# Biases made among the stick-breaking units, and another order at the end of each softmax tile

### What is the reference?

```python
def stick_breaking(q, k, v, q_pos, k_pos):
    z = jnp.einsum('bqhd,bkhd->bhqk', q, k).astype(jnp.float32) * (q.shape[-1] ** -0.5)
    past = k_pos[None, :] < q_pos[:, None]
    log_keep = jnp.where(past, jax.nn.log_sigmoid(-z), 0.0)
    after = lax.cumsum(log_keep, axis=3, reverse=True) - log_keep
    a = jnp.where(past, jnp.exp(jax.nn.log_sigmoid(z) + after), 0.0)
    return jnp.einsum('bhqk,bkhd->bqhd', a.astype(v.dtype), v)
```

```python
    return g[..., 0:1] * o_c + g[..., 1:2] * o_s + g[..., 2:3] * o_w
```

### What does the change do?

Prelude: `OH` is split. `OH1`, the larger part, lies in `small` (in the place of the later job buffers), `OH2` in the arena. The loads of the constants are issued first, the page table last. PE waits for the constants alone and then starts the units; the pieces of the prelude run at given steps of the loop over units: near strips at steps 2 and 4, position means at 6, nine lookups at each of the steps 7 to 14, the compressed keys at 9 and 13; DVE's parts at steps 2, 4, 7, 11, 14, 16, 18 and 20, ACT's at 10. They use banks 6 and 7. POOL starts without `bias_ready`; its eight gathers come four and four at tiles 6 and 7, in pairs, after `bias_ps`, because their buffers lie where `OH1` is.

Tile ends: DVE makes the weights before it waits for the last value product, then reads both halves of bank 6 and signals `o_read`, then bank 7 (`oc2_read`), and adds. PE's first value product of a tile waits for `o_read`, the transposes of the previous tile's result come at step 4 instead of 2 (after the last tile still at 2), the compressed scores wait for `oc2_read`, and their transposes for `oB_evac`. ACT's copy moves to step 4 as well.

```diff
         @block.sync
         def _(sy):
+            sy.dma_start(late, C_d[:, c_early:c_late]).then_inc(S2["c2_in"], 16)
+            sy.dma_start(OH2, OH_d[:, OH1W:]).then_inc(S2["oh2_in"], 16)
+            sy.dma_start(OH1, OH_d[:, 0:OH1W]).then_inc(S2["oh_in"], 16)
             sy.dma_start(idx_c, RO_d).then_inc(S2["pt_in"], 16)
             for s in range(4):
                 sy.dma_start(idx_pt[s:128:4, :], I["page_table"].rearrange("b j -> j b")).then_inc(S2["pt_in"], 16)
-            sy.dma_start(late, C_d[:, c_early:c_late]).then_inc(S2["c2_in"], 16)
-            sy.dma_start(OH[:, :], OH_d).then_inc(S2["oh_in"], 16)
-
-            sy.wait_ge(S2["near_ready"], 1)
+
+            sy.wait_ge(S2["near_ready"], 2)
...
-            CMP_AT = (0, 0, 0, 0, 0, 2, 3, 3)
-            pool.wait_ge(S2["idx_ready"], 1)
-            pool.wait_ge(S2["bias_ready"], 1)
+            CMP_AT = (0, 0, 0, 0, 0, 0, 4, 4)
...
+                    pool.wait_ge(S2["idx_ready"], 1)
+                    pool.wait_ge(S2["bias_ps"], 1)
+                for g0 in range(first, first + CMP_AT[t], 2):
+                    for g in (g0, g0 + 1):
+                        cmp_gather(g)
+                    for g in (g0, g0 + 1):
+                        pool.wait_ge(cmp_sem(g), 16 * cmp_turn(g))
+                    for g in (g0, g0 + 1):
+                        cmp_sum(g)
...
+            def biases(x):
+                if x in (2, 4):
+                    pe.wait_ge(S2["oh2_in"], 16)
...
+                        last = MM(bank(6 + n)[:, 0:NEAR], tab[:, h:h + 1].broadcast_to([33, 128]), OH2[:, o:o + NEAR], start=True, stop=True)
...
+                if 7 <= x < 15:
+                    for at, rows in lookups[(x - 7) * 9:(x - 7) * 9 + 9]:
+                        last = MM(bank(6)[:, at:at + 4], rows, tab[:, :], start=True, stop=True)
+                    if x == 14:
+                        last.then_inc(S2["bias_ps"], 1)
...
+            pe.wait_ge(S2["c2_in"], 16)
             for x in range(len(units) + 3):
                 u = x - 1
+                biases(x)
...
                     if w % 8 == 0 and t:
-                        pe.wait_ge(S2["oB_ready"], t)
+                        pe.wait_ge(S2["o_read"], t)
...
-                if step == 2 and t >= 1:
+                if t >= 1 and step == (4 if t < NT else 2):
                     pe.wait_ge(S2["oB_ready"], t)
+                    if t < NT:
+                        pe.wait_ge(S2["lc_ready"], t + 1)
...
-                        pe.wait_ge(S2["oB_evac"], t)
+                        pe.wait_ge(S2["oc2_read"], t)
...
+                    weight = lambda n: cB[:, T % 2, 4 * n:4 * n + 4][:, :, None].broadcast_to([128, 4, 64])
+                    dve.wait_ge(S2["o_done"], 8 * t)
+                    if T:
+                        dve.wait_ge(S2["oB_tp"], T)
+                    V.tensor_tensor(heads(oBs), heads(bank(6)[:, 0:256]), weight(1), ALU.mult)
+                    V.tensor_tensor(heads(oB2), heads(bank(6)[:, 256:512]), weight(2), ALU.mult).then_inc(S2["o_read"], 1)
+                    dve.wait_ge(S2["oc2_done"], t)
+                    V.tensor_tensor(heads(oB3), heads(bank(7)[:, 192:448]), weight(0), ALU.mult).then_inc(S2["oc2_read"], 1)
+                    dve.wait_ge(S2["o_read"], t)
+                    chain(V.tensor_tensor(oBs, oBs, oB2, ALU.add))
+                    dve.wait_ge(S2["oc2_read"], t)
+                    V.tensor_tensor(oBs, oBs, oB3, ALU.add).then_inc(S2["oB_ready"], 1)
```

More of the change, by code:

```diff
@@ L963, in build @@
         cursor[0] = 0
+        OH1 = small[0:33, 0:OH1W]
         sB = [tmp(1024) for _ in range(2)]
@@ L993, in build @@
                  "s_ready", "p_ready2", "pt_tp", "pt_evac", "o_done", "gB_e", "gB_ready", "lc_done", "lc_ready",
-                 "pc_exp", "pc_ready", "pc_tp", "pc_evac", "oc2_done", "oB_ready", "oB_tp", "oB_evac", "ch2A", "ch2V",
+                 "pc_exp", "pc_ready", "pc_tp", "pc_evac", "oc2_done", "oB_ready", "o_read", "oc2_read", "oB_tp", "oB_evac", "ch2A", "ch2V",
                  "ch2P")
@@ L1090, in _ @@
             ident = K("ident")
[L1091 to L1115, removed]
+            lookups = [(4 * j, OH1[:, 1856 - 64 * j:1984 - 64 * j]) for j in range(30)]
+            lookups += [(120 + 4 * r, OH1[:, OHC + 128 * r:OHC + 128 * r + 128]) for r in range(NSEL - 1)]
@@ L1164, in _ @@
             pe.wait_ge(S2["oA_evac"], NT)
+            pe.wait_ge(S2["kc_ready"], 1)
             for j in range(len(jobs) + 3):
@@ L1223, in _ @@
             nc.scalar.preload_act_table_set("natural_log_exp_and_others")
[L1224 to L1227, removed]
             A(gB[:, :, :], NGt[:, :, :], ACT.Exp, scale=-1.0).then_inc(S2["gB_e"], 1)
-            act.wait_ge(S2["bias_ready"], 1)
             for u in range(len(units) + 2):
+                if u == 10:
+                    act.wait_ge(S2["kc_done"], 1)
+                    chain(A(kn2j, bank(7)[0:16, 0:64], ACT.Square, accum_out=kn1[:, :]))
+                    chain(A(kn2[:, :], kn1[:, :], ACT.Ln, bias=eps[0:16, :], scale=1.0 / 64))
+                    A(kn2[:, :], kn2[:, :], ACT.Exp, scale=-0.5).then_inc(S2["kc_r"], 1)
                 if u < len(units):
@@ L1294, in _ @@
             last.then_inc(S2["idx_ready"], 1)
[L1295 to L1315, removed]
             dve.wait_ge(S2["gB_e"], 1)
@@ L1323, in _ @@
+            dve.wait_ge(S2["c2_in"], 16)
             for u in range(len(units) + 2):
+                biases(u)
                 if u < len(units):
@@ L1370, in _ @@
                                           gB[:, T, :].rearrange("p (h b) -> p b h", b=3), ALU.mult))
[L1371 to L1375, removed]
-                        if b:
-                            last = V.tensor_tensor(oBs, oBs, oB2, ALU.add)
-                            if b == 1:
-                                chain(last)
-                    last.then_inc(S2["oB_ready"], 1)
+                    weight = lambda n: cB[:, T % 2, 4 * n:4 * n + 4][:, :, None].broadcast_to([128, 4, 64])
[10 more added lines that the diff above has]
+                    V.tensor_tensor(oBs, oBs, oB3, ALU.add).then_inc(S2["oB_ready"], 1)
                 if t < NT and step == 3:
```

84 lines of the change are left out of this document (66 added, 18 removed).

### What did one profiled run look like?

One profiled execution on the slowest core, in us unless ns is written; L12 is line 12 of the kernel. 1 busy time (PEld: TensorE's weight loads), 2 busy tenths in 40 slices (PEclk: granted clock), 3 DMA queues, 4 the chain that ended last, 5 costly groups with the idle time before them and its releaser, 6 DMA issues. The chain is left out here.

```text
span 2355.5 us, 26080 instructions
## 1 busy us (share of the span) xinstructions
PE 2044.3 (87%) x9964; PEld 1459.1 (62%) x9964; DVE 851.3 (36%) x1413; ACT 531.5 (23%) x1132; POOL 442.0 (19%) x548
## 2 busy tenths in 40 slices
PE   5999999984899788888699999999999949999991
PEld 2345555543766666687598878778744337777771
DVE  1233232222243565446476555552211141111113
ACT  1112222221266344422212122121110001111110
POOL 0000000000146422010112322321000023333323
PEclk9889999995699789955899999999999959999996
DMA  8010000001021211074455655553331039999116
GB/s 302 1 47 24 24 24 24 24 21 41 23 90 55 72 37 36 2 279 150 154 151 175 216 188 178 178 187 105 112 103 56 36 137 421 372 355 362 67 49 236
DMA packets 140937, 301.34 MB, mean 128 GB/s; under 512 B 28420, under 2 KB 92589, under 8 KB 127213
## 3 DMA queue, kind: packets, MB, share of 16 engines
q0 software_dynamic: 43840, 197.23, 22.8%
q1 hardware_dynamic: 97006, 102.85, 13.6%
HBM read 294.88 MB, written 36.59 MB: 141 GB/s over the span
## 5 line engine op out<-in xcount | busy, mean ns | idle before, releaser
L801 PE MATMUL PS<-arena,OT 128*128 128x492 f32 (+1 forms) x720 | 338.6, 623 | 11.2 <-ACT small L502 7.5
L1995 PE MATMUL PS<-rows_high,gate_high 128*128 128x344 f32 x768 | 261.9, 341 | 16.3 <-DVE rows_low L2117 16.3
L1997 PE MATMUL PS<-rows_high,gate_low 128*128 128x344 f32 x768 | 248.3, 323 | 0.0
L1996 PE MATMUL PS<-rows_low,gate_high 128*128 128x344 f32 x768 | 248.3, 323 | 0.0
L801 PEld LDWEIGHTS PS<-arena,OT 128*128 128x128 f32 (+1 forms) x720 | 135.3, 194 | 180.3 <-issue 162.6
L1995 PEld LDWEIGHTS PS<-rows_high,gate_high 128*128 128x128 f32 x768 | 147.5, 192 | 46.0 <-issue 39.3
L1996 PEld LDWEIGHTS PS<-rows_low,gate_high 128*128 128x128 f32 x768 | 147.0, 191 | 2.0
L1997 PEld LDWEIGHTS PS<-rows_high,gate_low 128*128 128x128 f32 x768 | 147.1, 191 | 0.0
L2251 PE MATMUL PS<-TT,small 128*128 128x512 f32 (+1 forms) x288 | 136.9, 638 | 1.5 <-PEq L193 1.5
L2001 PE MATMUL PS<-OT,small 128*128 128x344 f32 x384 | 126.5, 452 | 0.0
L2554 PE MATMUL PS<-TT,OT 128*128 128x256 f32 x512 | 118.9, 387 | 6.6 <-DMA arena_last<-in_w_eu,small 5.2
(11 more groups left out here) (499 smaller groups left out, 3279.9 us busy)
## 6 DMA issues: line engine op xcount, KB each, us to landing
gate<-in_w_in SPq DMA_DIRECT2D x32, 512.0 KB, 5.5
slot_rows<-small SPq DMA_DIRECT2D x32, 512.0 KB, 3.2
arena<-in_w_in SPq DMA_DIRECT2D x5, 1968.0 KB, 19.0
OT<-in_x_prompt SPq DMA_DIRECT2D x8, 512.0 KB, 4.6
hT_scratch<-OT SPq DMA_DIRECT2D x8, 512.0 KB, 3.8
small<-in_w_branch SPq DMA_DIRECT2D x32, 128.0 KB, 6.9
arena_last<-in_x_prompt SPq DMA_DIRECT2D x8, 512.0 KB
normed_rows<-arena_last SPq DMA_DIRECT2D x8, 512.0 KB, 2.6
```

What stands on the lines that cost most here:

```text
L801: last = MM(bank(PBANK[c])[0:R, 0:CH], hTs[:, j, 0:R], W1[:, j, c * CH:(c + 1) * CH], start=(j == 0), stop=(j == KD - 1))
L1995: MM(G, H[:, k, :], hTh[:, k, cols], start=(k == 0), stop=False)
L1996: MM(G, H[:, k, :], hTl[:, k, cols], start=False, stop=False)
L1997: MM(G, L[:, k, :], hTh[:, k, cols], start=False, stop=(k == KD - 1))
```

### What were the times without the change?

| | |
|---|---|
| median of 3 runs | 2354.99 us (2348.19 to 2358.0) |
| the profiled execution | 2357.29 us, its span in the trace 2355.5 us |
| PE busy | 2044.3 us, 87% of the span |
| DVE, ACT, POOL busy | 851.3, 531.5, 442.0 us |
| mean granted clock of PE | 0.89 |

### What was expected?

Bounds: a serial prelude, PE in the units, PE's waits and lowered clock in the jobs. Gains of 25.1 (start of the jobs) and 30.5 (tile ends), 55.6 us, take 2357.3 to 2301.7; as a median 2300, range 2284 to 2330.

### Faster or slower?

Change in run time: -2.3%.

The changed kernel takes 2302.9 us (median of 4 runs, 2287.9 to 2304.5) against 2353.8 of the kernel before: the ratio is 0.9768, interval 0.9747 to 0.9789. The profiled execution took 2303.3 us, its span 2300.4. Forecast was 2300, range 2284 to 2330.

The account below looks back on a forecast made before the run.

Parts of the forecast that it names:

- First softplus: Stage start: with the prelude off the path, VectorE is ready about 587 against 635.89; 48.9 us won, bounds 45.4 and 53.
- PE's added work: Units, where PE has no slack: lookups 14.5 us, near products 1.3, compressed keys' products about 1; sum 16.8 us lost.
- The clock in the units: Units: two clock falls under lookups, 4 us together (bounds nothing and 44), and a half-clock restart of 1 us.
- POOL's stall: First job: PE waits about 1.5 to 2 us for queries behind POOL's four gather pairs; bounds 0 and 8.
- Start of the jobs: End of the units: 48.9 - 1 - 16.8 - 4 - 2 = 25.1 us earlier.
- Waits at the tile ends: Jobs: of PE's 32.2 us of waits before the transposes, 12 stay and 20 us are won.
- The clock in the jobs: Jobs: the clock should not fall where no wait is left; 10.5 us won, bounds 0 and 18.5.
- the signs named: Softplus near 587, units 7-14 at 5.5 us, first job near 750 (POOL releasing), waits under 12 us, jobs' clock above 0.92.
- Rival (1): Units 7 to 14 run mostly at half clock: loss 20 to 44 us instead of 4, 2316 to 2340; chance 0.13.
- (2): First job: POOL becomes the bound through slower gather pairs; at 24 us a pair, 2311 us; chance 0.08.
- (4): Tile ends do little, `lc_ready` becomes the new wait: the jobs win 10 us, 2320; chance 0.06.
- (3): Clock stays low from unit 7 through the tiles after the lookups: kernel slower, up to 2416 us; chance 0.03.

Follow-up runs that it names:

- `all_three`: Changed kernel with lookups in threes, POOL's gathers three ahead and the page table issued right behind the constants: 2303.7 us, ratio 0.9779.
- `lookups_split`: Changed kernel with each unit's nine lookups in threes, ahead of the scores, the running sums and the value products: 2315.3 us, ratio 0.9812.
- `lookups_in_one`: Changed kernel with all 68 lookups ahead of unit 14 instead of nine in each of units 7 to 14: ratio 0.979, one run left out.
- `changed_again`: The changed kernel run again without an edit, for a second trace: 2296.5 us (2289.0 to 2307.1).
- `index_later`: Changed kernel with VectorE's page-table wait, index operations and those on the gates moved into its unit 6: 2300.3 us, ratio 0.9773.

### Why was the prediction right, step by step?

The forecast of 55.6 us met 55.1 in the first trace. That it met so closely is in part luck: the two later traces of the same kernel give 50.2 and 61.1 us, and the terms below are off in opposite ways. The stages behind, taken as unchanged, were 2.5 us longer in the first trace and 1.5 and 1.7 us shorter in the other two, so that is scatter and no effect of the change.

- First softplus: 48.9 predicted, 49.7 measured (65.80 to 16.06). The choice within 45.4 to 53 was right: the page table landed behind the one-hots, at 581.79. The one-hots themselves came earlier than the 582 assumed: the DMA moved 243 GB/s in the microsecond ahead of 578.0 and 25 and 6 in the two after it, so the large loads were nearly through at 578. The Trainium skill ("DMA: Bandwidth & Descriptors", "Queues, rings and completion order") says that each DMA engine takes descriptors in ring order; this trace agrees, and `all_three`, with the table ahead of the one-hots, has it 5 us earlier.
- PE's added work: 16.8 predicted. At full clock the units grew from about 137.7 (139.08 less half of 2.8) to 156 us, 18 us. A block of nine costs 2.09 us, not 1.93, so the lookups 15.8 and not 14.5; the two near products at unit 4 took 1.5 and the small products of the keys and means 1.4. PE's idle time in the units hardly changed (9.0 to 9.3 us).
- The clock in the units: 5 us predicted (a restart of 1, two falls of 2 each), 9 to 12 measured, as the half-clock time went from 3 us to 20 to 27. This is the step that was under-sized, but less by the lookups than by what stands around them. The lookups gave three falls, 10 us at half clock, about 5 us for the 4 predicted. The restart kept PE at half clock for 7 us, 6 of them busy: 3 us for 1. And the fall after the longer wait at a tile's end, in two of three traces, costs another 3 us that no term held. The bound of 44 us for the lookups was not reached; in `lookups_split` half clock cost about 30 us. The Trainium skill's rule ("TensorE: Matmul & The Clock Gate", "Part 1: The HAM clock gate (the "warmup" mystery)") that activity releases the throttle is contradicted again, by 27.5 us of busy PE in 28 at 0.51.
- POOL's stall: 2 us predicted, none at the first job in the three traces of the changed kernel (0.35 us at the second tile in one), 2.7 us there in two variants and 3.4 at the second tile in `lookups_in_one`. Four pairs and two query tiles took 91.3 us, 89.8 predicted. The place was right.
- Start of the jobs: 25.1 predicted, 22.9, 18.8 and 18.8 us.
- Waits at the tile ends: 20 of 32.2 predicted, 23.3 measured in the first trace, 22 and 25 in the others; in early tiles less was left than I allowed for POOL's stretching.
- The clock in the jobs: 10.5 predicted; 34.0 - 23.3 = 10.7 in the first trace, about 6 and 13 in the others (27.7 less 22.0 and 37.7 less 24.9). The reason given, that the clock should not fall where no wait is left, held in part. In the kernel before each of the tile ends at 869, 900, 932 and 966 had a fall of 3.5 to 7 us; the last three are gone in all three traces, the one at 869 in two of them (the first has its 10.4 us there, after a wait of 2.1). But at the start of the jobs it still fell, for 22 to 38 us of work at half clock where 47 had been.
- Of the signs named, the first softplus (585.41 for 587), the waits (8.9 us, under 12) and the jobs' clock (0.93 and 0.93, but 0.89 in `changed_again`, for 0.92) came as said. Units 7 to 14 took 5.7 us where no fall lay, not 5.5, at a mean clock of 0.90 from 609.48 to 661.07. The first job (751.37 for 750) had ScalarE as its releaser, not POOL. PE did wait for `lc_ready`, one of the signs of being wrong: once, 1.8 us, in the first trace, and not in the other two.
- Rival (1) did not come true: half clock held a fifth of the 51.6 us of units 7 to 14, not most of them. (2) did not either: POOL's pairs took 20.7 to 22.8 us, not 24. Nor did (4), and nothing of (3) was seen.

Part of the 15 us over which the changed kernel's time scatters is where the clock falls; why a stretch of full work falls in one execution and not in another stays open.

### What carries over to other kernels?

A serial prelude can move among the main loop's units, but its TensorE work comes back in full and can cost clock on top: here 16 us of lookups in blocks of nine cost 5 us more in the changed kernel and up to 14 in its variants (half of the half-clock time among them), and the same lookups in threes 19 and 27. Measure the block size; of the three tried, nine had the least half clock. Work moved ahead of the loop's first stage gains only where PE would otherwise have stood: `index_later` won 4.6 us at the first softplus and nothing at the end. Where an engine waits for a result that nobody needs soon, move the consumer past a job or two: that was worth more than shortening the chain (without it, 28.7 of the 32.2 us of waits stayed). After such a change look for what is now just in time (here POOL's gathers), since a further gain ahead of it may be lost there.

### What did the hardware show beside this?

- PE at half clock for 10.4 us while busy for all of it, after a wait of 2.10 us (826.68), and at full clock at the same instructions of the next execution, after a wait of 1.14 us (840.64): the four score products took 2.48 us at 829.07 and 1.33 at 842.64 in `changed_again`.
- A product of VectorE on 12 columns took 0.17 us (at 992.33 in the kernel before) or, beside POOL's sums (837.26 to 842.46), 2.15 us (at 837.47). The wait that ends just after it, at 842.20, is the longest of the eight, 5.50 us.
